# A streaming encoder step on eight cores: the order of ScalarE's work in a prefix scan, a split load of vectors, and three stores of the output

**Profiler page.** How to read it: one execution, slowest core, us unless ns; L and a number is a source line. 1 busy time by engine, 2 the same in 40 slices (tenths; PEclk the granted TensorE clock), 3 DMA queues, 4 the chain that set the end, 5 groups by cost and what they waited for, 6 DMA issues and landing times.

```text
span 621.8 us, 12071 instructions; the slowest of 8 cores (620.1 to 621.8 us)
## 1 busy us (share of the span) xinstructions
PE 611.7 (98%) x4014; PEld 571.7 (92%) x4014; DVE 358.3 (58%) x692; ACT 285.6 (46%) x534; POOL 130.7 (21%) x96
## 2 busy tenths in 40 slices
PE   8999999999999999999999999999999999999996
PEld 7898888888989999999999987789999999999995
DVE  3898765784238499999988885218300233334001
ACT  4754546655347677777767556243211211112111
POOL 3022211110005333343326565103001000000000
PEclk9999999999999999999999999999999999999999
DMA  8971761220727787788988875678668798899821
GB/s 243 331 247 38 180 227 70 67 72 1 220 68 193 201 264 220 229 220 222 278 265 223 223 212 173 193 210 266 204 207 259 219 299 268 261 264 271 263 75 40
DMA packets 37838, 124.15 MB, mean 200 GB/s; under 512 B 7089, under 2 KB 7489, under 8 KB 37762
## 3 DMA queue, kind: packets, MB, share of 16 engines
q1 hardware_dynamic: 37778, 123.38, 67.7%
HBM read 121.96 MB, written 1.40 MB: 198 GB/s over the span
## 4 chain that ended last, share of the span: by engine, by line
PE 86%; DVE 4%; DMA 3%; issue 3%; ACT 3%; DVEq 0%; SPq 0%; ACTq 0%
PE banks L575 20%; PE banks L601 19%; PE banks L647 12%; PE banks L576 10%; PE banks L949 7%; PE banks L775 6%; DMA xk<-xpk 2%; PE banks L892 2%; PE banks L897 2%; PE banks L723 2%; DMA wfr<-w 1%; DVE ev L1151 1%; ACT wh L1449 1%; PE banks L968 1%; PE banks L969 1%
## 5 line engine op out<-in xcount | busy, mean ns | idle before, releaser
L576 PE MATMUL banks<-h,wl 128*128 128x210 f32 (+1 forms) x352 | 91.3, 259 | 0.0
L575 PE MATMUL banks<-h,wh 128*128 128x420 f32 (+1 forms) x288 | 89.8, 374 | 0.0
L601 PE MATMUL banks<-hf,raw 128*128 128x146 f32 x608 | 77.1, 287 | 0.0
L601 PEld LDWEIGHTS banks<-hf,raw 128*128 128x128 f32 x608 | 76.3, 189 | 0.0
L576 PEld LDWEIGHTS banks<-h,wl 128*128 128x128 f32 x352 | 67.1, 191 | 0.2 <-issue 0.2
L575 PEld LDWEIGHTS banks<-h,wh 128*128 128x128 f32 x288 | 54.1, 188 | 2.4 <-issue 0.2
L1684 ACT ACTIVATE banks<-apad,vec_s 128x210 f32<-128x210 f32 (+1 forms) x44 | 22.1, 502 | 65.0 <-DVE apad L1039 64.6
L575 PE MATMUL banks<-h,whx 128*128 128x420 f32 x160 | 49.0, 369 | 0.0
L601 PE MATMUL banks<-hf,rawx 128*128 128x146 f32 x352 | 45.0, 287 | 0.0
L775 PE MATMUL banks<-wfh,xth 128*128 128x512 f32 x112 | 44.7, 399 | 0.0
L601 PEld LDWEIGHTS banks<-hf,rawx 128*128 128x128 f32 x352 | 44.4, 189 | 0.1
(11 more groups left out here) (259 smaller groups left out, 1351.0 us busy)
## 6 DMA issues: line engine op xcount, KB each, us to landing
raw<-w SPq DMA_DIRECT2D x136, 512.0 KB, 5.2
rawx<-w SPq DMA_DIRECT2D x64, 512.0 KB, 5.1
wfr<-w SPq DMA_DIRECT2D x8, 512.0 KB, 11.8
xt<-xpt SPq DMA_DIRECT2D x7, 512.0 KB, 5.8
xk<-xpk SPq DMA_DIRECT2D x7, 512.0 KB, 7.6
lng_s<-lng SPq DMA_DIRECT2D x2, 512.0 KB
lnb_s<-lnb SPq DMA_DIRECT2D x2, 512.0 KB
x<-xin SPq DMA_DIRECT2D x2, 452.0 KB, 6.8
```

Source lines behind the costliest of these rows:

```text
L575: pe.matmul(bank[:, 0:2 * T], hi, rhs, start=first, stop=skip, skip_group_check=skip)
L576: return pe.matmul(bank[:, 0:T], lo, rhs[:, 0, :], start=False, stop=last or skip, skip_group_check=skip)
L601: mm = pe.matmul(bank[:, 0:T1], raw_unit(u)[:, k * P:(k + 1) * P], src[:, k, :], start=k == 0, stop=k == KD - 1)
```

**Timings so far.**

- median of 3 runs: 623.76 us (623.37 to 623.77)
- the profiled execution: 623.45 us, span of its slowest core 621.8 us
- TensorE busy: 611.7 us (98% of the span)
- VectorE, ScalarE, GpSimd busy: 358.3, 285.6, 130.7 us
- prefix, in the chain of waits: 54.4 to 164.5 us
- F and I products, one matmul of 128x512: 390 to 399 ns in the profile, issued one every 0.23 us

**Computes.**

```python
proj = h @ w_in                       # h = rms_norm(x); split into q, fz, i, g, p
log_f = logaddexp(log(lb), log1p(-lb) + log_sigmoid(fz))
k = (1 - lb) * sigmoid(-fz)
S_t = diag(f_t) S_{t-1} + k_t v_t^T   # v = i;  o_t = S_t^T q_t
...
conv = conv_b + sum(full[:, j:j+T] * conv_w[j] for j in range(3))   # in each FFN
y = (gelu(conv) * gate) @ w_out
...
y = rms_norm(x, norm_final)           # the output
```

**Modification.** In the prefix loop ScalarE takes `et`'s exponential and the keys' exponential first, and squares and copies the next block's rows after them. The conv taps are split from the first load of vectors and loaded after the second prefix block's rows, with a semaphore for their users. The final multiply and the store of the output are done in three pieces of 2, 3 and 3 feature blocks, no longer in two of 4.

```diff
+PIECES = ((0, 2), (2, 5), (5, KD))
...
-                sy.dma_start(vec[:, :], vec_d).then_inc(vec_loaded, 16)
+                sy.dma_start(vec[:, 0:V_CONV], vec_d[:, 0:V_CONV]).then_inc(vec_loaded, 16)
...
                 prefix(1)
+                sy.dma_start(vec[:, V_CONV:NVEC], vec_d[:, V_CONV:NVEC]).then_inc(taps_loaded, 16)
...
-                for d in range(0, KD, 4):
-                    sy.wait_ge(y_ready, d // 4 + 1)
-                    sy.dma_start(y_d[:, d:d + 4], yout[:, d:d + 4]).then_inc(stored, 16)
-                sy.wait_ge(stored, 16 * 9)
+                for i, (d, e) in enumerate(PIECES):
+                    sy.wait_ge(y_ready, i + 1)
+                    sy.dma_start(y_d[:, d:e], yout[:, d:e]).then_inc(stored, 16)
+                sy.wait_ge(stored, 16 * 10)
...
                     if l == 0:
+                        dve.wait_ge(taps_loaded, 16)
                         dve.wait_ge(stored, 64)
...
-                half = KD // 2
-                rr = r[:, L0:L0 + T1].rearrange("p (o c) -> p o c", o=1).to_broadcast([P, half, T1])
-                for d in range(0, KD, half):
-                    dve.wait_ge(y_gain, d + half)
-                    dve.tensor_tensor(yout[:, d:d + half, :], yout[:, d:d + half, :], rr, ALU.mult).then_inc(y_ready, 1)
+                for d, e in PIECES:
+                    rr = r[:, L0:L0 + T1].rearrange("p (o c) -> p o c", o=1).to_broadcast([P, e - d, T1])
+                    dve.wait_ge(y_gain, e)
+                    dve.tensor_tensor(yout[:, d:e, :], yout[:, d:e, :], rr, ALU.mult).then_inc(y_ready, 1)
...
                     act.activation(zt[:, n % 2, :], ps[n % 2], ACT.Copy, scale=rn).then_inc(z_ready, 1)
-                    if n + 1 < NPRE:
-                        prefix_square(n + 1)
-                        prefix_high(n + 1)
                     act.wait_ge(a_ready, n + 1)
                     act.activation(et[:, :], et[:, :], ACT.Exp).then_inc(e_ready, 1)
                     if n:
                         prefix_keys(n - 1)
+                    if n + 1 < NPRE:
+                        prefix_square(n + 1)
+                        prefix_high(n + 1)
                     tree_exp(2 * n - 1)
...
+                    if l == 0:
+                        act.wait_ge(taps_loaded, 16)
```

More of the change, by code:

```diff
@@ L205, in build @@
         hi_done, lo_dve, lo_pool, unit_used = sem("hi_done"), sem("lo_dve"), sem("lo_pool"), sem("unit_used")
-        hf_ready = sem("hf_ready")
+        hf_ready, taps_loaded = sem("hf_ready"), sem("taps_loaded")
         grp_done, bank_free, half_sum = sem("grp_done"), sem("bank_free"), sem("half_sum")
```

**After the run.** About level: a run takes 0.2% more time than it did.

The changed kernel takes 624.9 us at the median, against 623.8 us for the kernel before: a ratio of 1.002, with a 95% interval of 1.0013 to 1.0027. That is slower by about 1.1 us, outside the forecast range of 622.5 to 624.2 us. The profiled execution took 624.74 us, with spans of 622.1 to 623.2 us (620.1 to 621.8 before). In the sets of the experiments further down the granted clock of most cores was cut for long stretches, so that their times are some 20 to 35 us longer and spread by more than the effect, and the readings there are waits and the last microseconds, not totals.

A forecast was written before the change was run, and what follows sets the result against it. The prediction took TensorE to bound the prefix scan and summed -0.8 + 0.8 - 0.25 - 0.1, some 0.35 us less, to 623.4 us, range 622.5 to 624.2, with chance 0.84 of no change within 0.2%.

The forecast's parts named there:

- Taking the exponentials first removes TensorE's wait for the keys, 0.8 us: Prefix, after block 2's products: with both exponentials done before TensorE asks, its wait of about 0.8 us goes.
- In block 0 the square and the high half then come late, and TensorE waits 0.8 us: Prefix block 0: low half ready at 66.1 to 66.2, wanted at 65.36, so a new wait of about 0.8 us.
- Both halves of the move cancel: ScalarE's new order in the prefix: 0.8 us removed at the keys, 0.8 us added in block 0.
- Later blocks don't wait: Prefix blocks after block 0: some 10 us lie between the one point and the other, so no new wait.
- the case that the forecast named for a slower time: Block 0's wait also in five later blocks, 0.8 us each: 4 us, about 627.5 us; chance of slower 0.06.
- The smaller first load brings the start 0.2 to 0.3 us forward: Kernel start: a fifth less vector load ahead of the first input's transfer, an estimated 0.2 to 0.3 us earlier.
- A last store that is a quarter smaller saves 0 to 0.2 us: Kernel end: three multiplies take slightly more than two's 1.44 us, but the smaller last store nets 0 to 0.2 us saved.

**Why the prediction was wrong.**

The main cause of the slower time is a pair of costs of about the same size. One is a new wait of TensorE ahead of the products of block 1, the second of the prefix's seven blocks: 1.10 us on the mean of the cores in the profiled execution, against 0.40 us of waiting for the keys (ScalarE's second exponential) that the change removes there. The other is the third store, which brings the end 0.75 us later. With 0.13 us by which the prefix's first product starts later (53.88 to 54.01 us, mean; the single cores of the two kernels lie between 53.1 and 54.8, so this is no more than their spread), that is 1.10 - 0.40 + 0.75 + 0.13 = 1.58 us; the mean span grew from 621.1 to 622.8 us, the longest from 621.8 to 623.2, and the timed kernel by 1.1 us. The division is that of the trace's waits; the times of the kernels with parts of the change spread too much to give it. Only on cores whose granted clock stayed at 0.995 or more can spans be compared, and there the means are 621.4 us before, 622.2 with three stores and the split load, 621.7 with the new order from block 1 on as well, and 622.5 with the whole change: roughly 0.8 us for the stores and 0.8 for block 0, less 0.5 for the later blocks (each with a standard error of 0.3 to 0.4 us).

- **Taking the exponentials first removes TensorE's wait for the keys, 0.8 us.** Right on the core it was read from, but only four of eight cores had that wait; the others got nothing. It also differs between kernels that keep the old order: none, one, two, four and seven of eight cores have it in five of them, seven with the old order put back into the changed kernel. In five kernels with the new order no core has it.
- **In block 0 the square and the high half then come late, and TensorE waits 0.8 us.** (The square is taken for the norm of the next block, and the high half is what the low half, TensorE's next operand, is made from.) The mechanism was right, and so was the place: with the order changed alone all eight cores wait there, and with block 0 left in the old order none does. The size was off. It is 0.81 or 0.82 us on four cores, and 1.24 to 1.60 on the other four. VectorE's instruction for the exponential's input ends 0.55 us after a GpSimd add on every core, so that it takes 1.01 us where it begins late under that add and 1.44 to 1.80 where it begins early (0.69 with no such add beside it), and the wait is its time less about 0.2 us on each core. ScalarE used to fill that time with the square and the high half. That the forecast's 0.8 met the core it was read from is partly luck: the instruction took 1.01 us there and not the 1.17 of the kernel before, and from its end to TensorE's start it took 4.30 us, not some 4.1.
- **Both halves of the move cancel.** This step failed. They cancel on the core that was read (the slowest before) and on two others like it (0.81 us added, 0.80 removed); a fourth core with the wait for the keys loses 0.6 us (1.44 added, 0.83 removed), and the four without it lose all that is added, 0.82 to 1.60 us. On the mean of the cores 0.70 us is lost. The time is that of the slowest core, and the cores that had no wait to lose had spans shorter by 0.4 to 1.7 us: the change uses up that room.
- **Later blocks don't wait.** Right: with the new order from block 1 on, there is no such wait on any core. So the case that the forecast named for a slower time, this wait in five more blocks and 4 us in all, did not come; the time grew by 1.1 us through the other two.
- **The smaller first load brings the start 0.2 to 0.3 us forward.** Not seen: the first input's transfer took 5.99 us on the slowest core before and 6.57 after; on the mean of the cores it landed 6.80 us after the start of the span before and 6.83 after, and the prefix starts no earlier. The split alone left the median within 0.1 us.
- **A last store that is a quarter smaller saves 0 to 0.2 us.** This is the other step that failed, in its sign. The last issue ends about as early as before (2.15 us after the norm's exponential, against 2.09), but from the last issue to the end it takes 3.07 us instead of 2.37, and nearly all of it lies after the last packet: 1.62 us instead of 0.89. Three stores alone show the same (1.68), two stores put back into the changed kernel undo it (0.79), and two stores whose last is just as small don't have it (0.93; 2.57 us from the last issue to the end). The forecast counted bytes and instructions, and the cost sits in the wait for the stores' report: the second and third store are reported 2.84 and 3.11 us after their issue begins, where the two larger ones took 2.40 and 2.41. What makes that report later with three stores stays open.

**What to carry to other kernels.**

When an engine's order is changed in a loop, the first round is read by itself: there, work that looked late may have been filling a wait, as the square and the high half did while VectorE prepared the exponential's input. A wait that the trace of one core shows is looked up on all cores before its removal is counted, since the slowest core sets the time. The last stores are judged by when they are reported done and not by their bytes: here a third store cost 0.75 us at the end although the last packet left as soon after the last issue as with two (some 1.5 us).

**What was not expected of the hardware.**

With three stores to the output at the end, 1.5 to 1.7 us pass between the last packet and the end of the span (means of four kernels; single cores 0.7 to 2.4), against 0.8 to 0.9 with two (six kernels; single cores 0.7 to 1.3). The lateness grows from store to store: over the four kernels the three are reported 2.1 to 2.3, 2.8 to 3.1 and 3.1 to 3.2 us after their issue begins (means of the cores). The spread with three is wide: in one kernel two cores were as quick as with two stores (4.20 and 4.36 us from the final norm's exponential to the end, where two equal stores take 4.4 to 4.5 on the mean) and another took 6.18.
